# Attention summed feature by feature with weights divided beforehand, a three-pass output projection, and a one-product mask

### Which function is being tuned?

```python
def moba_attention(xn, w_qkv, w_o, cos, sin):
    qkv = (xn @ w_qkv).reshape(b, s, 3, N_HEADS, HEAD_DIM)
    q, k, v = [jnp.transpose(qkv[:, :, i], (0, 2, 1, 3)) for i in range(3)]
    q = apply_partial_rope(q, cos, sin)
    k = apply_partial_rope(k, cos, sin)
    ...
        s_own = jnp.einsum('bhqd,bhkd->bhqk', qc, k_own).astype(jnp.float32) * scale
        s_own = jnp.where(kpos[None, :] <= qpos[:, None], s_own, NEG_INF)
        p = jax.nn.softmax(jnp.concatenate([s_sel, s_own], axis=-1), axis=-1)
    ...
    return out @ w_o

def second_block(...):
    ...
        x = x + y
        x = x + squared_relu_mlp(rms_norm_2(x, norm_mlp[i]), mlp_w_up[i], mlp_w_down[i])
```

### What was edited?

The mask is added by one product per head, with an identity and a mask that VectorE has copied to fp32r. GpSimd (heads 0 to 5) and VectorE (heads 6 and 7) divide the exponentials by their row sums before they are transposed. The values are the stationary factor, so that the sum comes out with features on the partitions and is not transposed again; the sums of heads 0 to 5 stand between the transposes of heads 4 to 6. VectorE interleaves row maxima, reciprocals and copies. The output projection uses three fp32r products per tile, and its weights and input are split by ScalarE and VectorE, half of the weights during the query/key/value projection. The result goes to banks 4 to 7, and the following transposes go to banks 0 to 3.

```diff
-    causal = reg(3 * P)
+    ident_r, neg_r = [parts(n, "arena", taken["arena"] + a * P, P) for a, n in enumerate(("ident_r", "neg_r"))]
...
+    o_hi = [parts(f"att_o_hi{i}", n, c, HALF_U) for i, (n, c) in enumerate((("X1", 0), ("X2", 0), ("params", 2 * D), ("arena", 4096)))]
...
+    POOL_HEADS = AT_H - 2
+    def max_count(h):
+        return h + 1 if h < 4 else 2 * h - 2
+    def reciprocal_count(h):
+        return 2 * h + 5 if h < 4 else h + 9
...
+    TURN_BANK = (0, 4)
...
+        for h in range(POOL_HEADS):
+            pool.wait_ge(S("row_stat"), reciprocal_count(h))
+            nc.gpsimd.tensor_scalar(sc_[:, h, 0:P], sc_[:, h, 0:P], sums[:, 0, h:h + 1], None, ALU.mult)
+            nc.gpsimd.tensor_scalar(sc_[:, h, P:3 * P], sc_[:, h, P:3 * P], sums[:, 1, h:h + 1], None, ALU.mult).then_inc(S("p_normed"), 1)
...
-                mm(B[h % 4][:, 0:P], ident, C("neg"), start=True, stop=False)
-                mm(B[h % 4][:, 2 * P:3 * P], ident, C("neg"), start=False, stop=False)
+                mm(cube(B[h % 4], 4)[:, 0:3:2, :], ident_r, neg_r.unsqueeze(1).broadcast_to([P, 2, P]), start=True, stop=False)
...
+            def weighed_values(h):
+                o, v = B[h // 2][:, (h % 2) * SEQ:(h % 2 + 1) * SEQ], slice(h * P, (h + 1) * P)
+                pe.wait_ge(S("p_made"), h // 2 + 5)
+                pe.wait_ge(S("pT_out"), h + 1)
+                mm(o, vv[:, 0, v], pT[:, h, 0:2 * P], start=(h % 2 == 0), stop=False)
+                last = mm(o[:, P:SEQ], vv[:, 1, v], pT[:, h, 2 * P:3 * P], start=False, stop=(h % 2 == 1))
+                if h % 2:
+                    last.then_inc(S("o_psum"), 1)
             for h in range(AT_H):
-                pe.wait_ge(S("p_made"), h + 1)
+                if h < POOL_HEADS:
+                    pe.wait_ge(S("p_normed"), h + 1)
+                else:
+                    pe.wait_ge(S("row_stat"), reciprocal_count(h))
                 if h >= 4:
                     pe.wait_ge(S("pT_out"), h - 3)
                 for j in range(3):
                     last = tr(B[4 + h % 4][:, j * P:(j + 1) * P], sc_[:, h, j * P:(j + 1) * P], ident)
                 last.then_inc(S("att_psum"), 1)
-            pe.wait_ge(S("p_made"), 8)
-            for h in range(AT_H):
-                pe.wait_ge(S("pT_out"), h + 1)
-                o, v = slice((h % 4) * P, (h % 4 + 1) * P), slice(h * P, (h + 1) * P)
-                mm(B[h // 4][:, o], pT[:, h, 0:P], vv[:, 0, v], start=True, stop=True)
-                mm(B[2 + h // 4][:, o], pT[:, h, P:2 * P], vv[:, 0, v], start=True, stop=False)
-                mm(B[2 + h // 4][:, o], pT[:, h, 2 * P:3 * P], vv[:, 1, v], start=False, stop=True).then_inc(S("att_psum"), 1)
-            turn(qk, "att_made", 0, "four_psum")
+                if 4 <= h < 7:
+                    weighed_values(2 * h - 8)
+                    weighed_values(2 * h - 7)
+            weighed_values(6)
+            weighed_values(7)
             for n in range(4):
                 i, half = n // 2, n % 2
-                u = U_TWO + 6 + half
-                if i == 0:
-                    landed(pe, u)
-                for k in range(KD):
-                    if n == 0 and k % 2 == 0:
-                        turned(2, k // 2)
-                    last = mm(B[n], xT[:, k, i * P:(i + 1) * P], slab(u, k), start=(k == 0), stop=(k == KD - 1))
+                w_lo = wlo[:, (U_TWO + 6 + half) % SLOTS, :]
+                for p_, x_ in enumerate((xTH, xTL, xTH)):
+                    for k in range(KD):
+                        if n == 0 and k % 2 == 0 and p_ < 2:
+                            pe.wait_ge(S(("turned_act", "turned_dve")[p_]), 4 + k // 2 + 1)
+                        if i == 0 and k % 4 == 0 and p_ != 1:
+                            pe.wait_ge(S("split_lo" if p_ else "split_hi"), SPLIT0 + 12 + 2 * half + k // 4 + 1)
+                        w_ = w_lo[:, k * 512:(k + 1) * 512] if p_ == 2 else o_hi[2 * half + k // 4][:, (k % 4) * 512:(k % 4 + 1) * 512]
+                        last = mm(B[4 + n], x_[:, k, i * P:(i + 1) * P], w_, start=(p_ == 0 and k == 0), stop=(p_ == 2 and k == KD - 1))
                 last.then_inc(S("att_o"), 1)
...
-            turn(X0, "res", 4 * m, "xT_turned")
+            turn(X0, "res", 4 * m, "xT_turned", TURN_BANK[m])
...
+        def att_o_hi(n):
+            u, half = U_TWO + 6 + n // 2, slice((n % 2) * HALF_U, (n % 2 + 1) * HALF_U)
+            landed(sc, u)
+            act(o_hi[n], slot(u)[:, half], ACT.Copy).then_inc(S("split_hi"), 1)
...
+            if n in (8, 9, 10):
+                att_o_hi(n - 8)
...
-            sc.wait_ge(S("max_made"), h + 1)
+            sc.wait_ge(S("row_stat"), max_count(h))
...
-        four_copies(2)
+        for b in range(4):
+            sc.wait_ge(S("o_psum"), b + 1)
+            act(xTH[:, 2 * b:2 * b + 2, 0:SEQ], cube(B[b], 2), ACT.Copy).then_inc(S("turned_act"), 1)
+        att_o_hi(3)
         warm_sqrt()
...
-            split_hi(0, q, first=("att_psum", 32))
+            split_hi(0, q, first=("o_psum", 4))
...
+        line(nc.vector.tensor_copy(ident_r, ident))
+        line(nc.vector.tensor_copy(neg_r, C("neg")))
...
+        def att_o_lo(n):
+            u, half = U_TWO + 6 + n // 2, slice((n % 2) * HALF_U, (n % 2 + 1) * HALF_U)
+            dve.wait_ge(S("split_hi"), SPLIT0 + 12 + n + 1)
+            tt(wlo[:, u % SLOTS, half], slot(u)[:, half], f32(o_hi[n]), ALU.subtract).then_inc(S("split_lo"), 1)
+        def row_maxima(h):
+            dve.wait_ge(S("att_psum"), h + 9)
+            red(mxs[:, 0, h:h + 1], B[h % 4][:, 0:P], AX.X, ALU.max)
+            line(red(mxs[:, 1, h:h + 1], B[h % 4][:, P:3 * P], AX.X, ALU.max))
+            ts(mxs[:, :, h], mxs[:, :, h], -AT_D ** -0.5, None, ALU.mult).then_inc(S("row_stat"), 1)
+        def turned_weights(h):
+            dve.wait_ge(S("att_psum"), h + 17)
+            nc.vector.tensor_copy(pT[:, h, :], B[4 + h % 4][:, 0:3 * P]).then_inc(S("pT_out"), 1)
+        for n in range(2):
+            att_o_lo(n)
         for g in range(1, 8, 2):
             dve.wait_ge(S("att_psum"), g + 1)
             nc.vector.tensor_copy(flat(qkT[:, 2 * g:2 * g + 2, :]), B[4 + g % 4]).then_inc(S("qkT_dve"), 1)
+        for h in range(4):
+            row_maxima(h)
         for h in range(AT_H):
-            dve.wait_ge(S("att_psum"), h + 9)
-            red(mxs[:, 0, h:h + 1], B[h % 4][:, 0:P], AX.X, ALU.max)
-            line(red(mxs[:, 1, h:h + 1], B[h % 4][:, P:3 * P], AX.X, ALU.max))
-            ts(mxs[:, :, h], mxs[:, :, h], -AT_D ** -0.5, None, ALU.mult).then_inc(S("max_made"), 1)
-        for h in range(AT_H):
-            dve.wait_ge(S("att_psum"), h + 17)
-            nc.vector.tensor_copy(pT[:, h, :], B[4 + h % 4][:, 0:3 * P]).then_inc(S("pT_out"), 1)
-        dve.wait_ge(S("p_made"), 8)
-        line(nc.vector.reciprocal(sums, sums))
-        for i in range(NT):
-            for hh in range(2):
-                dve.wait_ge(S("att_psum"), 24 + (4 if hh == 0 and i == 0 else 8))
-                rec = sums[:, i, 4 * hh:4 * hh + 4].unsqueeze(2).broadcast_to([P, 4, P])
-                last = tt(cube(qk[:, i, hh * 512:(hh + 1) * 512], 4), cube(B[2 * i + hh], 4), rec, ALU.mult)
-            last.then_inc(S("att_made"), 1)
+            dve.wait_ge(S("p_made"), h + 1)
+            if h < POOL_HEADS:
+                nc.vector.reciprocal(sums[:, :, h], sums[:, :, h]).then_inc(S("row_stat"), 1)
+            else:
+                line(nc.vector.reciprocal(sums[:, :, h], sums[:, :, h]))
+                ts(sc_[:, h, 0:P], sc_[:, h, 0:P], sums[:, 0, h:h + 1], None, ALU.mult)
+                ts(sc_[:, h, P:3 * P], sc_[:, h, P:3 * P], sums[:, 1, h:h + 1], None, ALU.mult).then_inc(S("row_stat"), 1)
+            if h < 4:
+                row_maxima(h + 4)
+            if h >= 2:
+                turned_weights(h - 2)
+        turned_weights(6)
+        turned_weights(7)
+        for b in range(4):
+            dve.wait_ge(S("turned_act"), 4 + b + 1)
+            tt(xTL[:, 2 * b:2 * b + 2, :], cube(B[b], 2), f32(xTH[:, 2 * b:2 * b + 2, 0:SEQ]), ALU.subtract).then_inc(S("turned_dve"), 1)
+        for n in (2, 3):
+            att_o_lo(n)
         def split_lo(m, q, jj=0):
-            lo_halves(mlp_base[m] + q, q, jj * 8 + (12 + 2 * (16 * m + q)))
-        four_copies(2)
+            lo_halves(mlp_base[m] + q, q, jj * 8 + (16 + 2 * (16 * m + q)))
         for q in range(2):
...
-            ins = tt(x, x, B[n], ALU.add)
+            ins = tt(x, x, B[4 + n], ALU.add)
```

More of the change, by code:

```diff
@@ L571, in keep_going, with turn @@
                 mm(B[bank], ident, cst[:, a:a + 512], start=True, stop=True)
-        def turn(src, made, count, name):
+        def turn(src, made, count, name, bank=4):
             for i in range(NT):
@@ L577, in turn @@
                 for k in range(KD):
-                    last = tr(B[4 + k // 2][:, (k % 2) * SEQ + i * P:(k % 2) * SEQ + (i + 1) * P], src[:, i, k * P:(k + 1) * P], ident)
```

(21 more changed lines are left out.)

### What did one profiled run look like?

The page is one execution under the profiler, slowest core; times in us unless marked ns, Lnnn a source line. Parts: engine busy times, 40 slices in busy tenths (PEclk is TensorE's granted clock), DMA queues, the critical chain, the costliest instruction groups (busy, mean ns, idle before and its releaser), DMA issues.

```text
span 1101.2 us, 13725 instructions
## 1 busy us (share of the span) xinstructions
PE 999.7 (91%) x5813; PEld 743.2 (67%) x5813; DVE 511.5 (46%) x786; ACT 351.9 (32%) x450; POOL 37.6 (3%) x68
## 2 busy tenths in 40 slices
PE   9989999999899984657868999999999999999996
PEld 7988787444446531313225788498999878989995
DVE  5973574263217201101027536455555656555654
ACT  3555301663104200101023525243434343434341
POOL 1400200011000000000000000000000000000000
PEclk9989999999999997888899999999999999999999
DMA  9723410144661899999996542344545444555510
GB/s 337 216 92 139 163 68 1 76 154 153 287 249 74 356 423 421 421 421 421 421 404 252 185 159 78 103 175 181 199 182 188 155 153 154 183 199 179 202 76 39
DMA packets 67126, 229.60 MB, mean 209 GB/s; under 512 B 4080, under 2 KB 5392, under 8 KB 54272
## 3 DMA queue, kind: packets, MB, share of 16 engines
q1 hardware_dynamic: 65216, 223.51, 53.2%
q0 software_dynamic: 1632, 5.26, 1.4%
q10 hardware_dynamic: 224, 0.07, 0.0%
HBM read 227.77 MB, written 1.05 MB: 208 GB/s over the span
## 4 chain that ended last, share of the span: by engine, by line
PE 75%; DMA 12%; DVE 9%; issue 2%; SPq 2%; ACT 1%; DVEq 0%; ACTq 0%
PE bank L1212 16%; PE bank L1223 16%; PE bank L995 5%; DMA ring<-in_expert_w_up 5%; PE bank L649 4%; DMA arena<-in_expert_w_up 3%; PE bank L1121 3%; PE bank L638 3%; PE bank L888 3%; PE bank L919 3%; PE bank L1188 3%; PE bank L625 2%; DMA arena<-in_expert_w_down 2%; DVE arena L1697 2%; PE bank L1126 2%
## 5 line engine op out<-in xcount | busy, mean ns | idle before, releaser
L2120 DVE TENSOR_TENSOR w_lo<-ring,w_hi 128x2048 fp32r<-128x2048 f32 x76 | 170.7, 2288 | 97.3 <-ACT w_hi L1509 97.3
L1509 ACT ACTIVATE w_hi<-ring 128x2048 fp32r<-128x2048 f32 x76 | 141.1, 1908 | 87.9 <-PE bank L1223 86.9
L1212 PE MATMUL bank<-xT_hi,w_hi 128*128 128x256 f32 x512 | 143.9, 281 | 2.6 <-DVE xT_lo L2108 2.6
L1212 PE MATMUL bank<-xT_hi,w_lo 128*128 128x256 f32 x512 | 143.5, 280 | 0.0
L1212 PE MATMUL bank<-xT_lo,w_hi 128*128 128x256 f32 x512 | 143.2, 280 | 0.0
L1223 PE MATMUL bank<-w_hi,hidden_lo 128*128 128x512 f32 x256 | 99.9, 390 | 0.0
L1223 PE MATMUL bank<-w_lo,hidden_hi 128*128 128x512 f32 x256 | 99.8, 390 | 0.0
L1223 PE MATMUL bank<-w_hi,hidden_hi 128*128 128x512 f32 x256 | 99.6, 389 | 0.0
L1212 PEld LDWEIGHTS bank<-xT_hi,w_hi 128*128 128x128 f32 x512 | 96.1, 188 | 3.5 <-issue 3.0
L1212 PEld LDWEIGHTS bank<-xT_lo,w_hi 128*128 128x128 f32 x512 | 96.5, 188 | 0.5
L1212 PEld LDWEIGHTS bank<-xT_hi,w_lo 128*128 128x128 f32 x512 | 96.0, 187 | 0.0
(11 more groups left out here) (482 smaller groups left out, 1658.6 us busy)
## 6 DMA issues: line engine op xcount, KB each, us to landing
ring<-in_mlp_w_up SPq DMA_DIRECT2D x32, 1024.0 KB, 6.4
ring<-in_mlp_w_down SPq DMA_DIRECT2D x32, 1024.0 KB, 6.7
ring<-in_w_in SPq DMA_DIRECT2D x22, 1024.0 KB, 7.4
ring<-in_expert_w_down SPq DMA_DIRECT2D x22, 1024.0 KB, 19.6
ring<-in_expert_w_gate SPq DMA_DIRECT2D x16, 1024.0 KB, 15.5
ring<-in_expert_w_up SPq DMA_DIRECT2D x16, 1024.0 KB, 17.2
arena<-in_expert_w_gate SPq DMA_DIRECT2D x15, 1024.0 KB, 12.3
arena<-in_expert_w_up SPq DMA_DIRECT2D x15, 1024.0 KB, 14.3
```

The costliest lines, as they stand in the source:

```text
L1212: last = mm(B[4 + (2 * j + pr) % 4][:, cc * SEQ:(cc + 1) * SEQ], w_[:, k * 512 + c * P:k * 512 + (c + 1) * P], x_[:, k, 0:SEQ], start=(k = ...
L1509: act(whi[:, n % 2, half], slot(u)[:, half], ACT.Copy).then_inc(S("split_hi"), 1)
L2120: tt(wlo[:, u % SLOTS, half], slot(u)[:, half], f32(whi[:, n % 2, half]), ALU.subtract).then_inc(S("split_lo"), 1)
```

### How fast was the old version?

| | |
|---|---|
| median of 3 runs | 1102.89 us (1102.81 to 1104.96) |
| profiled execution, its own time | 1103.02 us |
| its span in the profile | 1101.2 us |
| mean granted TensorE clock | 0.967 of full speed |
| TensorE matmul (PE) busy | 999.7 us, 91% |
| VectorE (DVE) busy | 511.5 us, 46% |
| ScalarE (ACT) busy | 351.9 us, 32% |
| GpSimd (POOL) busy | 37.6 us, 3% |

### What was expected?

TensorE was taken to bound the changed stretch, with VectorE's list the new limit ahead of the projection. Savings of 5.6 + 4.2 us, less 0.3 for hand-overs, gave 9.5 us: 1093.4 us, between 1090.0 and 1097.5 in 8 cases of 10.

### Did it help?

About level: a run takes 0.45% less time than it did.

| | before | after |
|---|---|---|
| median of 9 runs each, side by side | 1104.68 us | 1099.13 us (1095.87 to 1101.38) |
| ratio of the runs, 95% interval | 1 | 0.9955 [0.9941, 0.9969] |
| profiled execution, its own time | 1103.02 us | 1098.82 us |
| its span | 1101.2 us | 1097.0 us |
| PE, DVE, ACT, POOL busy | 999.7, 511.5, 351.9, 37.6 us | 994.0, 521.7, 360.3, 46.3 us |

The account below looks back on a forecast made before the run.

Parts of the forecast that it names:

- the forecast's place: Output projection's start: near 679.6 to 680.5 us instead of 684.3, which is 4 to 4.7 us less.
- 96 products of the rounded type fp32r take 22.1 us instead of 27.70: Output projection: 96 fp32r products at 0.231 us each replace 32 float32 products, 5.6 us less, all on the path.
- GpSimd keeps up: Division ahead of the transposes: GpSimd keeps pace if 384 columns take about 1.1 us, three times its 128-column copy of 0.36.
- seven of eight heads' values run under the softmax: Attention ahead of the projection: seven heads' values can run under the softmax; the last head's take 0.7 us after VectorE's list.
- VectorE's list then becomes the limit: Ahead of the projection: TensorE's part shrinks below VectorE's list of 6.8, 4.4 and 2.8 us, which ends at 678.9 us.
- The rival: TensorE's short waits bring the lower clock; the 22.1 us projection takes twice as long, kernel about 1115 us; slower overall: 0.03.
- the MLPs move forward whole: MLPs behind the projection: bound by TensorE, they should start earlier by the whole gain.

### Why the prediction missed

The kernel gained 5 us, a ratio of 0.9955 [0.9941, 0.9969], where 9.5 us and 1093.4 us were forecast; the measured 1099.13 us lies above the range of 1090.0 to 1097.5 us. The kernel before took 1104.68 us beside it and 1102.89 us when the forecast was made; as a ratio the range is 0.9883 to 0.9951, and the measured one lies just above that too, with an interval that reaches in. The direction was right. The main cause of the missing part is that GpSimd's division of the exponentials, new ahead of the transposes, takes 1.5 us a head and so paces TensorE. With only these divisions left out, the output projection starts 5.7 us earlier (20.00 instead of 25.71 us after the transposes of queries and keys begin), which is the forecast's place, and the kernel takes 0.9909 [0.9888, 0.9931] of the time before; the forecast was 1093.4 / 1102.89 = 0.9914.

1. The forecast that 96 products of the rounded type fp32r take 22.1 us instead of 27.70 held. They took 22.20 us. All of the net gain comes from here: with the projection put back to float32, and the work on its weights' remainders left out, the time was that of the kernel before, 0.9995 [0.9982, 1.0008].

2. The forecast that GpSimd keeps up, if 384 columns take it about 1.1 us, three times its 128-column copy of 0.36, is the step that failed. The two multiplications by a reciprocal took 0.60 us (128 columns) and 0.93 us (256), 1.53 a head against 1.1, and the heads followed each other at 1.48 us. By estimate from these means, the second 128 columns cost 0.93 - 0.60 = 0.33 us, so nearly half of the shorter one is a price of the instruction. Six heads took 9.0 us, from 668.4 to 677.4 us, while ScalarE had finished its last exponential at 673.4. Nor was 1.1 us ever held against the pace of the other engines: ScalarE finished the exponentials of the first heads 0.8 us apart. At 1.1 us the first five heads would have been divided, by estimate, at 668.41 + 5.5 = 673.9 us, 14.0 us after the transposes of queries and keys began, where TensorE without GpSimd's divisions took up the fifth after 12.91 us. The Trainium skill, "GPSIMD Engine Reference", section 4.1, names VectorE instead of GpSimd for elementwise work, and says of GpSimd that it is about twice as slow with two inputs and roughly at line rate with one. The choice of VectorE agrees with the trace: given all heads, VectorE took 0.29 and 0.35 us for the same two divisions. The line rate does not: here the operation has one tensor input and a column of scalars, and 256 columns took GpSimd 0.93 us against VectorE's 0.35.

3. The forecast that seven of eight heads' values run under the softmax, and that VectorE's list then becomes the limit, failed as well. No head's values ran under the softmax: the first product with the values started at 676.80 us, 3.4 us after the last exponential, because the sums of heads 0 and 1 stand behind the transposes of head 4, which waited for GpSimd. VectorE waited 6.7 us for transposes. What it waited for was TensorE, which waited for GpSimd. Without GpSimd's divisions VectorE still waited 2.1 us for transposes, the first product with the values started only when the last exponential was done, and the last 7.09 us ahead of the projection were TensorE's alone.

4. The rival was that TensorE, waiting in short pieces, would be granted its lower clock level and the projection take twice as long. The mechanism came, at another place and for a smaller price. After three waits of 0.6 to 0.9 us for GpSimd, the granted clock was 0.50 of full speed (1.2 GHz, the lower of its two levels) from about 674.6 to 681.4 us and 1.00 again before the projection began at 685.6. What ran at the low level were transposes and value products: the first product with the values took 0.85 us against 0.43 later. With nothing but unused products put into the waits the clock stayed at 1.00, and the projection started 2.5 us earlier. Of the 5.7 us that GpSimd's divisions cost, 3.05 are the later start of head 4's transposes, the pace, and 2.66 are the time from there to the projection, the clock. The Trainium skill, "TensorE: Matmul & The Clock Gate", Part 1, states that the half rate is the default and that activity releases it; the trace agrees: 0.50 after the waits, 1.00 with the waits filled.

5. The projection was to start near 679.6 to 680.5 us, about 4 us earlier than before. It started at 685.64 us, 1.2 us later after the transposes of queries and keys than before. GpSimd's divisions make up the difference, but that the kernel without them meets the forecast's place is partly luck, since two errors cancel there. VectorE's list, 14.0 us by the forecast, took 683.44 - 669.79 = 13.65 us in that kernel, of which 2.1 were waits for TensorE. Its work was 2.4 us shorter than forecast, mainly because the forecast added up the whole time of each instruction where the next one starts before the last has ended: the maxima and scaling of a head followed those of the one before at 0.73 us, not 0.85, and a copy held up the next instruction for 0.46 us, not 0.55. And the values, which the forecast had under the softmax, came behind the last exponential.

6. The forecast that the MLPs move forward whole held. Their first product with the new input started at 711.00 us instead of 715.17, and the span went from 1101.2 to 1097.0: 4.2 us both times.

Giving the divisions to VectorE was not the way out. It does them in less than half of GpSimd's time, but in its own list, and TensorE then waited for VectorE and lost the clock as well: 0.9946 [0.9931, 0.9961], not to be told from the changed kernel. With the clock held up by unused products as well it was 0.9923 [0.9907, 0.9938]. A division between the exponentials and their transposes costs on either engine: with the clock held and VectorE dividing, the projection started 22.59 us after the transposes began, against 20.00 without GpSimd's divisions; before, it came once behind the values, in 1.9 us of VectorE. Whether the feature-by-feature sum could be kept with the division at another place was not tried.

### What carries over to other kernels?

When work is moved onto an idle engine, look at the new chain that runs through it: it must deliver each item within the period in which its consumer asks for one, and its price per item has to come from the same operation at that size, since the estimate from a copy of a third of the columns was 1.1 us here and the measured price 1.53. The waits that appeared here counted twice: 3.05 us as time, and 2.66 us through the clock of what ran right behind them. The cheaper projection kept its gain of 5.5 us, as the clock was whole again 4 us before it began. And a start that comes out where it was forecast does not show that the forecast's engine set it: look at whether that engine waits.

### What did the runs show of the hardware that was not expected?

VectorE's small scaling of two columns took 0.17 us whenever GpSimd was idle, and up to 0.55 us while GpSimd divided. In the changed kernel's timeline:

```profile
668.07 0.17 DVE L2198 TENSOR_SCALAR arena<-arena 128x2 f32<-128x2 f32 x1
...
670.43 0.55 DVE L2198 TENSOR_SCALAR arena<-arena 128x2 f32<-128x2 f32 x1
```

With VectorE dividing all heads and GpSimd idle, all eight took the same:

```profile
L2198 DVE TENSOR_SCALAR arena<-arena 128x2 f32<-128x2 f32 x8 | 1.4, 169 | 0.3
```

So VectorE lost 2.1 - 1.4 = 0.7 us in these eight; the chain runs through GpSimd at that time, so by this trace they did not enter the kernel's time. GpSimd's 256 columns took 0.91 us at 669.0 us, with VectorE at work on maxima, and 0.91 us at 674.9, with VectorE idle for part of it. Only the last of them, which began while VectorE was at its own division of 256 columns, took 1.01 us, and VectorE's then took 0.45 us against 0.35 a head later:

```profile
676.41 1.01 POOL L578 TENSOR_SCALAR arena<-arena 128x256 f32<-128x256 f32 x1
```

```profile
676.19 0.45 DVE L2219 TENSOR_SCALAR arena<-arena 128x256 f32<-128x256 f32 x1
...
677.71 0.35 DVE L2219 TENSOR_SCALAR arena<-arena 128x256 f32<-128x256 f32 x1
```

The same 1.01 us stood there with TensorE's waits filled and with the projection in float32. So the two engines slowed each other, VectorE by more. The Trainium skill, "GPSIMD Engine Reference", section 8, says that GpSimd shares its memory interfaces with VectorE and contends with VectorE's instructions that run in a two-port mode or have two inputs from on-chip memory. The trace agrees that some instructions contend and others do not: the scaling and the division grew longer, the row maxima next to them (0.41 us) did not; in which mode the scaling and the division ran, no run here shows.
